# A hybrid decoder block on eight cores: a new order of all stages over 16 attention steps, with late softmax division

## The edit

The order is rewritten: a chunk is 16 steps, each with one half unit of scores; transposes follow in even steps and PV in odd ones, one unit later (the last unit in the next chunk's steps 0 and 1). All other stages, merges and the recurrent branch included, are dealt over the 16 steps. The softmax division moves behind PV: probabilities are written undivided in bf16 by the exponential, transposed, and PV is computed with tokens on the partitions (64 columns a matmul), where one VectorE operation divides and one gates; four transposes (YT) then bring it back to channels on partitions. The attention gate is also computed with tokens on partitions, as 16 matmuls of 256 columns a tile instead of 8 of 512. W_out comes through the weight ring too (four more pieces a chunk, 16 matmuls of 256 columns a tile). Both PSUM copies of transposed probabilities are ScalarE's (one was VectorE's), and YT's copy as well. Buffers that shared memory are now apart; gates of the recurrence have two buffers where they had four. The weight casts are 21 transfers in the new order's sequence, where they were 15 and one for W_out.

```diff
-P_RX, P_RG, P_K, P_V, P_Q, P_AG, P_ML, P_MO = 0, 4, 8, 9, 10, 14, 18, 26
+P_K, P_Q, P_V, P_RX, P_AG, P_RG, P_ML, P_MO, P_O = 0, 1, 5, 6, 10, 14, 18, 26, 34
...
+        def rx(i):
+            yield "RX", n, 2 * i
+            yield "RX", n, 2 * i + 1
+            yield "CV", n, 2 * i
+            yield "CV", n, 2 * i + 1
+        def gates(i):
+            yield "CB", n, 2 * i
+            yield "GA", n, 2 * i
+            yield "CB", n, 2 * i + 1
+            yield "GA", n, 2 * i + 1
+        def rec(i):
+            yield "RG", n, 2 * i
+            yield "RS", n, i
+            yield "RG", n, 2 * i + 1
+            yield "RY", n, 2 * i
+            yield "RY", n, 2 * i + 1
...
+        proj = {
+            0: [("Q", n, 2), ("Q", n, 3)],
+            1: [("V", n, 0), ("V", n, 1), *rx(0)],
+            2: [("AG", n, 0), ("AG", n, 1), ("AG", n, 2), ("AG", n, 3), *gates(0)],
+            3: [*merge(0), *rec(0)],
+            4: [*merge(1), *rx(1)],
+            5: [("Q", n, 4), ("Q", n, 5), *merge(2)],
+            6: [*gates(1), ("Q", n, 6), ("Q", n, 7), *rec(1)],
+            7: [*merge(3), *rx(2)],
+            8: [*merge(4), *gates(2)],
+            9: [*merge(5), *rec(2)],
+            10: [("AG", n, 4), ("AG", n, 5), ("AG", n, 6), ("AG", n, 7)],
+            11: [*rx(3), *merge(6)],
+            12: [*gates(3), *merge(7), *ahead("Fs", 0, 1)],
+            13: [*rec(3), *out(0, 1)],
+            14: [*out(2), *ahead("Ft", 0, 1), *ahead("Fs", 2, 3), *out(3, 4)],
+            15: [*out(5, 6), *ahead("Ft", 2, 3), *out(7)],
         }
         yield "K", n, 0
         yield "Q", n, 0
         yield "Q", n, 1
         yield "K", n, 1
+        for k in range(16):
+            u = k // 2
+            prev = (n, u - 1) if u else (n - 1, 7)
+            yield "S", n, k
+            if prev[0] >= 0:
+                if k % 2 == 0:
+                    yield "T", prev[0], 2 * prev[1]
+                    yield "T", prev[0], 2 * prev[1] + 1
+                else:
+                    yield "PV", prev[0], prev[1]
...
+            yield from proj[k]
+            if prev[0] >= 0 and k % 2:
+                yield "YT", prev[0], prev[1]
...
 # TensorE
             def Tr(ch, k):
-                e.wait_ge(S["nrm"], 4 * (H + 1))
+                e.wait_ge(S["ex"], 4 * (H + 1))
...
-                    for kb in range(2):
-                        ins = e.matmul(bank(("PV", ch, u))[r * 64:(r + 1) * 64, :], lhsT=vbuf[:, b + kb, c0:c0 + 64],
-                                       rhs=PT(u)[:, r * 2 + kb, :], start=(kb == 0), stop=(kb == 1))
+                    for j in range(4):
+                        o0 = (4 * r + j) * 64
+                        for kb in range(2):
+                            ins = e.matmul(bank(("PV", ch, u))[:, o0:o0 + 64], lhsT=PT(u)[:, r * 2 + kb, j * 128:(j + 1) * 128],
+                                           rhs=vbuf[:, b + kb, c0:c0 + 64], start=(kb == 0), stop=(kb == 1))
...
 # ScalarE
-                        e.activation(out=SC[s][:, k, :], in_=SC[s][:, k, :], func=AF.Exp, scale=-1.0, bias=nm[s][:, k:k + 1],
-                                     accum_out=den[s][:, k:k + 1]).then_inc(S["ex"], 1)
-                elif ph == "T" and i % 2 == 0:
+                        e.activation(out=P(H)[:, k, 0:257], in_=SC[s][:, k, :], func=AF.Exp, scale=-1.0, bias=nm[s][:, k:k + 1],
+                                     accum_out=den[U % 2][:, c:c + 1]).then_inc(S["ex"], 1)
+                elif ph == "T":
...
+                elif ph == "YT":
+                    e.activation(out=yga[ch % 2][:, 4 * p:4 * p + 4, b * 128:(b + 1) * 128],
+                                 in_=bank(("YT", ch, i))[:].bitcast(BF16)[:, 0:512].rearrange("p (j q) -> p j q", j=4),
+                                 func=AF.Identity).then_inc(freed(("YT", ch, i)), 1)
...
 # VectorE
-                elif ph == "N":
-                    e.reciprocal(out=rden[s][:], in_=den[s][:]).then_inc(S["rc"], 1)
-                    for k in range(4):
-                        e.tensor_scalar(out=P(H)[:, k, :], in0=SC[s][:, k, 0:256], scalar1=rden[s][:, k:k + 1], scalar2=None,
-                                        op0=ALU.mult).then_inc(S["nrm"], 1)
-                elif ph == "T" and i % 2:
-                    e.tensor_copy(out=PT(U)[:, :, h * 256:(h + 1) * 256],
-                                 in_=bank(("T", ch, i))[:].bitcast(BF16).rearrange("p (a b) -> p a b", a=4)).then_inc(freed(("T", ch, i)), 1)
                 elif ph == "PV":
-                    e.scalar_tensor_tensor(out=yga[:, 4 * p:4 * p + 4, b * 128:(b + 1) * 128],
-                                           in0=bank(("PV", ch, i))[:].rearrange("p (j q) -> p j q", j=4), scalar=0.5,
-                                           in1=AW[:, 4 * p:4 * p + 4, b * 128:(b + 1) * 128], op0=ALU.mult,
-                                           op1=ALU.mult).then_inc(freed(("PV", ch, i)), 1)
+                    e.reciprocal(out=rden[U % 2][:], in_=den[U % 2][:]).then_inc(S["rc"], 1)
+                    e.tensor_tensor(out=yo[:].rearrange("p (a b) -> p a b", a=8), in0=bank(("PV", ch, i))[:].rearrange("p (a b) -> p a b", a=8),
+                                    in1=rden[U % 2][:].rearrange("p (a b) -> p a b", b=1).broadcast_to([128, 8, 64]),
+                                    op=ALU.mult).then_inc(freed(("PV", ch, i)), 1)
+                    e.scalar_tensor_tensor(out=yg[U % 2][:], in0=yo[:], scalar=0.5, in1=sg[i % 4][:], op0=ALU.mult,
+                                           op1=ALU.mult).then_inc(S["yg"], 1)
```

More of the change, by code:

```diff
@@ L17 @@
 N_CORES = 8
-NP = 34
+NP = 38
 NRING = 6
@@ L70, in steps @@
     for n in range(nch + 1):
[L71 to L95, removed]
-            continue
[L98 to L113, removed]
+        cur, old, nxt = n < nch, n > 0, n + 1 < nch
@@ new lines, in merge, with out, ahead @@
+        def merge(m):
+            if old:
+                yield "ML", n - 1, m
+                yield "MO", n - 1, m
+        def out(*ks):
+            if old:
+                for k in ks:
+                    yield "O", n - 1, k
+        def ahead(ph, *tts):
+            if nxt:
+                for tt in tts:
+                    yield ph, n + 1, tt
+        def rx(i):
[3 more added lines that the diff above has]
+            yield "CV", n, 2 * i + 1
@@ new lines, in gates @@
+        def gates(i):
[9 more added lines that the diff above has]
+            yield "RY", n, 2 * i + 1
+        if not cur:
+            yield "T", n - 1, 14
+            yield "T", n - 1, 15
+            yield "ML", n - 1, 0
+            yield "PV", n - 1, 7
+            yield "ML", n - 1, 1
+            yield "YT", n - 1, 7
+            yield "MO", n - 1, 0
+            yield "MO", n - 1, 1
+            for m in range(2, 8):
+                yield from merge(m)
+            yield from out(*range(8))
+            continue
@@ L119, in steps @@
         yield "K", n, 1
[L120 to L150, removed]
+        for k in range(16):
[8 more added lines that the diff above has]
+                    yield "PV", prev[0], prev[1]
+                    if u == 0:
+                        yield "VP", n - 1, 0
+            yield from proj[k]
+            if prev[0] >= 0 and k % 2:
+                yield "YT", prev[0], prev[1]
+            if k == 7:
                 yield "KP", n, 0
         yield "KP", n, 1
-        yield "VP", n, 0
 def ring_tiles(ph, ch, i):
@@ L170, in pieces_of @@
     if ph == "RX":
-        return P_RX + i // 2
+        return [P_RX + i // 2]
     if ph == "RG":
-        return P_RG + i // 2
+        return [P_RG + i // 2]
     if ph == "K":
-        return P_K
+        return [P_K]
     if ph == "V":
-        return P_V
+        return [P_V]
     if ph == "Q":
-        return P_Q + i // 2
+        return [P_Q + i // 2]
     if ph == "AG":
-        return P_AG + i // 2
+        return [P_AG + i // 4 * 2, P_AG + i // 4 * 2 + 1]
     if ph == "ML":
-        return P_ML + i
+        return [P_ML + i]
     if ph == "MO":
-        return P_MO + i
-    return None
+        return [P_MO + i]
+    if ph == "O":
+        return [P_O + i % 2 * 2, P_O + i % 2 * 2 + 1]
+    return []
 def build_program(nch=NCH):
@@ L217, in build_program @@
     hb = [sb("hb%d" % i, [128, 1024], BF16) for i in range(2)]
-    xres = [sb("xres%d" % i, [128, 1024], F32) for i in range(3)]
+    xres = [sb("xres%d" % i, [128, 1024], F32) for i in range(2)]
     ot = [sb("ot%d" % i, [128, 1024], F32) for i in range(2)]
@@ L222, in build_program @@
     ygr = [sb("ygr%d" % i, [128, 8, TC], BF16) for i in range(2)]
-    yga = sb("yga", [128, 8, TC], BF16)
+    yga = [sb("yga%d" % i, [128, 8, TC], BF16) for i in range(2)]
     mrg = sb("mrg", [128, 8, TC], BF16)
@@ L228, in build_program @@
     SC = [sb("SC%d" % i, [128, 4, 257], F32) for i in range(2)]
[L229 to L232, removed]
+    probs = [sb("probs%d" % i, [128, 4, 258], BF16) for i in range(3)]
+    e2 = sb("e2", [128, 2, TC], F32)
+    yo = sb("yo", [128, 512], F32)
```

(125 more changed lines are left out.)

124 lines of the change are left out of this document (54 added, 70 removed).

## The computation

```python
h = rms_norm(x, g_pre)
rnn_x, rnn_gate, q, k, v, attn_gate, merge_logits = split(h @ W_in)
# recurrent branch
c = causal_depthwise_conv4(rnn_x) + b
r, i = sigmoid(blockdiag(c, w_a) + b_a), sigmoid(blockdiag(c, w_x) + b_x)
a = exp(-8 * r * softplus(-lam)); u = sqrt(1 - a * a) * i * c
y[t] = a[t] * y[t-1] + u[t]
br_rnn = (y * silu(rnn_gate)) @ W_rnn_out
# attention: 16 heads, 4 KV heads, window 128 in blocks of 128 x 256, ALiBi, a sink per head
m = max(max(scores), sink); p = exp(scores - m)
probs = p / (sum(p) + exp(sink - m))
br_attn = (probs @ v * silu(attn_gate)) @ W_attn_out
# merge
g_rnn, g_attn = sigmoid(merge_logits + b_gate)
out = x + rms_norm((g_rnn * br_rnn + g_attn * br_attn) @ W_out, g_post)
```

## Baseline

| what | before |
|---|---|
| time, median of 3 runs | 2055.68 us (2054.8 to 2056.29) |
| profiled execution: its own time, and its span | 2053.13 us, 2051.6 us |
| spans of the 8 cores | 2044.7 to 2051.6 us, granted clock 0.880 to 0.883 |
| busy TensorE | 1427.8 us (70%) |
| busy VectorE | 1070.9 us (52%) |
| busy ScalarE | 947.9 us (46%) |
| busy GpSimd | 414.3 us (20%) |
| first projection matmul of TensorE | at 175.98 us |
| scores after the first Q tiles of the last three chunks | at 1401.81, 1624.78 and 1852.87 us |
| last transposes of probabilities | at 1961.60 us |

### One profiled run, no edit

The page is one execution under the profiler, slowest core; times in us unless marked ns, Lnnn a source line. Parts: engine busy times, 40 slices in busy tenths (PEclk is TensorE's granted clock), DMA queues, the critical chain, the costliest instruction groups (busy, mean ns, idle before and its releaser), DMA issues.

```text
span 2051.6 us, 30327 instructions; the slowest of 8 cores (2044.7 to 2051.6 us)
## 1 busy us (share of the span) xinstructions
PE 1427.8 (70%) x7168; PEld 640.6 (31%) x7168; DVE 1070.9 (52%) x2766; ACT 947.9 (46%) x2084; POOL 414.3 (20%) x591
## 2 busy tenths in 40 slices
PE   0002566897759865997659864997669874997688
PEld 0001132343224422443224432443224432443233
DVE  1001566466655576456655575456654665466733
ACT  1001555455544654465444654465545654455422
POOL 2000310142013400251013400251014300241011
PEclk9998787799779986899779986999879986999889
DMA  9999121145114521244114521244114421343133
GB/s 139 124 116 165 56 93 63 52 135 174 52 46 141 173 91 54 94 154 144 52 50 136 175 92 54 90 151 151 52 62 146 163 93 41 113 151 117 52 104 113
DMA packets 54956, 216.72 MB, mean 106 GB/s; under 512 B 6368, under 2 KB 6368, under 8 KB 54112
## 3 DMA queue, kind: packets, MB, share of 16 engines
q1 hardware_dynamic: 53568, 194.33, 28.9%
q0 software_dynamic: 1216, 20.45, 8.4%
HBM read 218.42 MB, written 34.60 MB: 123 GB/s over the span
## 4 chain that ended last, share of the span: by engine, by line
PE 40%; issue 18%; DVE 15%; ACT 12%; another core or an unknown queue 5%; DMA 5%; POOL 4%; DVEq 1%; ACTq 1%; POOLq 0%; SPq 0%
PE bk L374 27%; PE bk L481 7%; DMA xt<-x 5%; DVE probs L761 4%; DVE cacc L692 4%; ACT SC L624 3%; PE bk L440 3%; POOL cacc L850 2%; ACT PTM L644 1%; ACT AW L579 1%; DVE SC L745 1%; DVE AW L719 1%; PE sbk L428 1%; ACT AW L573 1%
## 5 line engine op out<-in xcount | busy, mean ns | idle before, releaser
L374 PE MATMUL bk<-hT,wring 128*128 128x512 bf16 x3200 | 791.6, 405 | 113.0 <-DMA wring<-scr 113.0
L374 PEld LDWEIGHTS bk<-hT,wring 128*128 128x128 bf16 x3200 | 323.5, 103 | 534.1 <-issue 217.4
L624 ACT ACTIVATE SC<-SC,nm 128x257 f32<-128x257 f32 x512 | 254.3, 498 | 361.0 <-DVE nm L745 360.6
L440 PE MATMUL bk<-ident,probs 128*128 128x128 bf16 x1024 | 107.0, 268 | 316.6 <-DVE probs L761 316.6
L692 DVE SCALAR_TENSOR_TENSOR cacc<-xr,pv,cacc 128x512 f32<-128x512 f32 x192 | 144.3, 751 | 216.0 <-POOL cacc L850 201.7
L745 DVE CUSTOM_DVE_ANT_0 SC<-sbk,dmask_sb,dc 128x256 f32<-128x256 f32 x512 | 216.9, 480 | 61.6 <-PE sbk L428 61.5
L440 PEld LDWEIGHTS bk<-ident,probs 128*128 128x128 bf16 x1024 | 81.2, 120 | 343.3 <-issue 343.3
L555 ACT ACTIVATE xr<-bk 128x512 f32<-128x512 f32 x64 | 38.2, 598 | 273.4 <-PE bk L374 273.4
L761 DVE TENSOR_SCALAR probs<-SC,rden 128x256 bf16<-128x256 f32 x512 | 146.3, 349 | 26.2 <-DVE rden L754 23.1
L481 PE MATMUL bk<-wo,mrg 128*128 128x512 bf16 x512 | 151.1, 454 | 2.5 <-POOL mrg L879 2.5
L879 POOL TENSOR_TENSOR mrg<-PTM 128x512 bf16<-128x512 f32 x64 | 81.1, 1268 | 273.2 <-DVE PTM L792 273.2
(11 more groups left out here) (79 smaller groups left out, 1762.1 us busy)
## 6 DMA issues: line engine op xcount, KB each, us to landing
wring<-scr SPq DMA_DIRECT2D x272, 512.0 KB, 4.7
xt<-x SPq DMA_DIRECT2D x32, 512.0 KB, 6.1
xres<-x SPq DMA_DIRECT2D x32, 512.0 KB, 7.0
out<-xres SPq DMA_DIRECT2D x32, 512.0 KB, 2.9
scr<-wP POOLq DMA_DIRECT2D x3, 2048.0 KB, 112.9
scr<-wP POOLq DMA_DIRECT2D x8, 512.0 KB, 29.6
scr<-wP POOLq DMA_DIRECT2D x1, 4096.0 KB, 171.4
scr<-wP POOLq DMA_DIRECT2D x3, 1024.0 KB, 65.0
```

What stands on the lines that cost most here:

```text
L374: ins = e.matmul(bank(key)[:], lhsT=ws[:, d, j * 128:(j + 1) * 128], rhs=rhs[:, d, :], start=(d == 0), stop=(d == 7))
L440: ins = e.transpose(bb[:, c0:c0 + 128], P(H)[:, i, kb * 128:(kb + 1) * 128], ident[:])
L624: e.activation(out=SC[s][:, k, :], in_=SC[s][:, k, :], func=AF.Exp, scale=-1.0, bias=nm[s][:, k:k + 1], accum_out=den[s][:, k:k + 1]).then ...
```

## Timing with the edit

Slower: a run takes 8.4% more time than it did.

| | before | after |
|---|---|---|
| time, median | 2055.35 us (2054.8 to 2056.29) | 2234.66 us (2217.97 to 2264.5) |
| ratio, 95% interval | | 1.0843 [1.0788, 1.0898] |
| span of the profiled execution | 2051.6 us | 2216.1 us |
| granted clock, mean of the slowest core | 0.882 | 0.858 |
| busy TensorE / VectorE / ScalarE | 1427.8 / 1070.9 / 947.9 us | 1473.7 / 926.4 / 1041.2 us |

A forecast was written before the change was run, and what follows sets the result against it. TensorE was taken as bound by latency, not work, where the change acts. With 175 us of TensorE, 14 of gate waits and 8 of others a chunk: 176 + 8 x 197 + 95 = 1847 us, range 1765 to 1960 us.

The forecast's parts named there:

- That the wait for divided probabilities goes: TensorE's largest wait, 316.6 us or 40 us a chunk before: most of the 40 us was to go.
- That the start stays: Start of the kernel, bound by the casts' DMA (a 103.4 us wait), whose bytes stay; no gain was expected there.
- The wait of the gates, put at 14 us a chunk: Two gates back to back: the second's cvb waits on ScalarE behind the first's activations, 14 us a chunk, 6 before.
- The forecast's base of 6 us a chunk: Gate wait for cvb in the kernel before, taken as 6 us a chunk from 47.8 us in all.
- Eight microseconds a chunk for every other wait: TensorE's waits in a chunk other than the gates' were put at 8 us.
- A clock nearer 1.00, and 175 us of TensorE a chunk: In the chunks: granted clock stays nearer 1.00, and TensorE's work takes 175 us, some 8 of them added by the change.
- Together: Sum for one chunk: 175 us of TensorE, some 14 of gate waits and 8 of others, about 197 us.
- The strongest way to slower: In-order ScalarE waits for VectorE's scores in 16 steps: 227 us a chunk or more, about 2090 us; slower at all: 0.10.

## Review

### Why the prediction was wrong

The forecast was 1847 us, from 2055; measured were 2234.66 us, ratio 1.0843 (this ratio rests on a median of 2223.49 us, from which the distances below are taken). The forecast's range (1765 to 1960 us) and its direction both failed. The main cause is the gate matmuls: each waits on TensorE for a small conversion that ScalarE comes to too late. With only those conversions moved ahead, the kernel takes 2056.65 us, the time of the kernel before.

- **That the wait for divided probabilities goes.** Right: 316.6 us before, no such wait after. The division behind PV and the whole step between scores and transposes did it together; neither was tried alone.
- **That the start stays.** Right: the wait for the weight casts is 113.0 us before and 120.4 us after.
- **The wait of the gates, put at 14 us a chunk.** This is the step that failed first. It measured 33 us a chunk (264.9 us in all, 47.8 before). The forecast's base of 6 us a chunk spread a wait of the whole run over the chunks; in a steady chunk before it was 1.7 us. And it gave a price only to the second gate of a pair, which waits 2.40 us behind the first gate's activations on ScalarE; that part was 77.2 us, 9.7 a chunk, inside the 14. The first gates had no term. They wait 187.7 us: each conversion stands in ScalarE's order behind the exponentials of the same step, which wait for scores on VectorE, which there stand behind a convolution of 5.27 us, and then behind two copies of 1.0 us and up to four tanh. TensorE, with 7 us of projections, is there first. The Trainium skill says in "PSUM — Partial Sum Buffer", section "Engine vs sequencer instructions", that the queues of ScalarE and VectorE are strict FIFO. The trace agrees: the convolution that a conversion at 1181.47 us needed had ended by 1175.26 us, and ScalarE worked off what stands ahead of it first.
- **Eight microseconds a chunk for every other wait.** Also failed. In a chunk of 249.1 us TensorE is idle for 65.3 us, 32.5 of them at gates, so 33 us elsewhere, 11 of them for the output product's banks. A part that the forecast had no term for is the SyncE queue: it refills the weight ring before it sends a store, and with W_out in the ring it stood still until the last output tiles were done. VectorE waited 96.1 us for residual loads and TensorE 83.0 us for VectorE. With stores sent first, those are 3.6 and 34.4 us, and the kernel takes 2147.5 us, 76 us less. With the gates' order, the store queue and the copy on ScalarE all mended, a chunk still has 30 us of waits other than the gates', many of them small, so this term was too small by itself.
- **A clock nearer 1.00, and 175 us of TensorE a chunk.** Failed: the mean granted clock fell from 0.882 to 0.858 and TensorE is busy 184 us a chunk. After the change the stretches without waits in which the clock was 1.00 are rare, and waits of several microseconds stand in many steps. Behind two gate waits of 6.02 and 2.40 us the clock was 0.79 in one stretch of 4.9 us, and 1.00 in the next. With the gate waits taken down to 88.9 us it rose to 0.881 and busy time fell by 34.3 us for the same matmuls. Waits of 1.5 to 1.8 us at each gate, brought into the old order, did not lower it: 1.00 between two of them. The Trainium skill, "TensorE: Matmul & The Clock Gate", section "HAM oscillation — how this bites in real kernels", describes a kernel in which the slowdown is paid again after the wait of every pass of its loop. The traces agree for the long waits and not for these short ones.
- **Together.** Forecast 197 us a chunk, measured 249.1: 18.5 us of gates, 24.8 us of other waits and 8.8 us of busy TensorE are the difference of 52 us. With all three faults mended a chunk takes 213 us: TensorE is busy 174.5 us there, the 175 of the forecast, and the gates wait 8 us; what stays over the forecast is the other waits, 30 us for 8.
- **The strongest way to slower** was put as ScalarE no longer getting ahead, at 2090 us. Its kind was right, an in-order ScalarE behind VectorE's scores: the exponentials wait 453.5 us for them, 360.6 before. But it was taken as a limit of load. ScalarE is busy 47% of the time; it is where the conversions stand in its order that costs. The time even went above its 2090 us. Its chance was put at 0.10.

The main cause of the outcome is shown: with only the gate conversions placed earlier, and with one gate pair a little later, the kernel takes 2056.65 us, ratio 1.0013 [0.9996, 1.0031] to the one before. That takes back 8.3 of the 8.4 per cent. Swapping just two entries inside a pair, so that both conversions stand ahead of both matmuls, takes back 114 us (2109.19 us), and conversions placed right ahead of their matmuls in the old order make that 43 us slower (2099.85 us). The other two faults, the store queue (76 us) and the second copy on ScalarE (59 us), kept the new order from its gain: with all three mended it takes 1949.92 us, 5.1% below the kernel before. What stays open is how much of the gain of the swapped pair, and of the copy, is the clock: both traces lack records of 113 matmuls.

### What to carry to other kernels

When one order drives several in-order engines, look up for each matmul that needs a small conversion what stands ahead of that conversion on its own engine, and what that in turn waits for; it cost time in both orders here to produce it right ahead of its consumer, and placing it a stage earlier took the cost back. A busy share below 50%, as ScalarE's 47% here, does not say that an engine will be in time. A wait summed over a whole run is no price per chunk: look at a steady chunk. When a buffer comes into a ring that also feeds a queue of stores, check that the refill's wait does not hold the stores.

### What the runs showed of the hardware

What a wait on TensorE cost was not its length alone, and not the same each time. Taking away 176.0 us of gate waits (in a steady chunk of 4.6 to 6.9 us, each followed by one of about 2.4) also took 34.3 us off the busy time of the same 9216 matmuls (granted clock 0.858 to 0.881), while 44 us came back as other waits: 166 us of span. Adding 69.8 us of gate waits to the old order, 1.5 to 1.8 us each in the stretch looked at, cost 46.8 us of span and left the clock where it was (0.888, 0.882 before). The copy of 128x1024 bf16 from PSUM took 685 ns on VectorE and 1002 ns on ScalarE. The 512 KB ring loads landed in 3.4 us by the median after and 4.7 us before, though four more pieces a chunk were moved: they did not land later for W_out being in the ring.
